# Ten places moved in the queues of a hybrid decoder layer's kernel

### What is the reference?

```python
z = jnp.einsum('bsd,de->bse', rmsnorm(h, norm_g[l]), w_in[l])
(rg_x, rg_gate, fq, fk, fv, ff, f_gate,
 mq, mk, mv, mi, mf, mo, m_gate) = jnp.split(z, splits, axis=-1)
# rglru: conv over 4 steps, gates r and i from two block matmuls, then a scan h = a h + b
y_rg = rglru(rg_x, rg_conv_w[l], rg_conv_b[l], rg_wa[l], rg_ba[l], rg_wx[l], rg_bx[l],
             rg_lambda[l]) * jax.nn.silu(rg_gate)
# softmax attention with a learned decay, 8 heads of 64
y_fox = forgetting_attention(fq, fk, fv, ff, fox_b_f[l], fox_q_g[l], fox_k_g[l]) * jax.nn.silu(f_gate)
# matrix memory, 4 heads of 128, chunks of 128 tokens
y_ml = mlstm(mq, mk, mv, mi, mf, mo, ml_b_i[l], ml_b_f[l]) * jax.nn.silu(m_gate)
h = h + jnp.einsum('bse,ed->bsd', jnp.concatenate([y_rg, y_fox, y_ml], axis=-1), w_out[l])
gate = jax.nn.sigmoid(jnp.einsum('bsd,de->bse', rmsnorm(h, ple_norm_g[l]), w_ple_gate[l]))
h = h + gate * jnp.einsum('bsp,pd->bsd', p[l], w_ple[l])
```

### Which lines change?

Ten places move and no instruction is added or taken away. Step numbers count within a phase or, in the tail, along `beside(i)`. Phase 1: the second half of tile 1's RG gates from step 55 to 57, the spreading of the mLSTM maxima from 58 to 60. Phase 2: the own keys' transposes from 15 to 17 and their scores from 19 to 21, with unit 1's values and keys ahead of the copies that follow them. On ScalarE and VectorE the last chunk of the first mLSTM group and the first two of the second one are split earlier, and in the tail chunk 8's low part. The fox gate's two readings (`gate_parts` on ScalarE) go from 16 to 18, the product after them on VectorE from 18 to 19, the gate's first transposes from 21 to 22.

```diff
--- before.py
+++ after.py
@@ -61,7 +61,7 @@
 HIGH_AT = {0: (2,), 1: (3,), 3: (4,), 4: (5,), 5: (6,), 6: (7,), 8: (8, 9), 12: (10,), 13: (11, 12), 14: (13, 14, 15), 16: (16, 17),
            20: (18, 19, 20, 21, 22), 21: (23,), 24: (24,), 25: (25, 26), 26: (27,), 27: (28,), 29: (29,), 30: (30, 31),
            31: (32,), 32: (33,), 33: (34, 35)}
-LOW_AT = {0: (2,), 1: (3,), 3: (4,), 4: (5,), 7: (6,), 8: (7,), 9: (8,), 10: (9,), 13: (10,), 14: (11, 12, 13), 15: (14,), 17: (15,),
+LOW_AT = {0: (2,), 1: (3,), 3: (4,), 4: (5,), 7: (6,), 8: (7, 8), 10: (9,), 13: (10,), 14: (11, 12, 13), 15: (14,), 17: (15,),
           18: (16, 17), 19: (18, 19), **{n: (n,) for n in range(20, 26)}, 27: (26,), 28: (27, 28), 30: (29, 30), 31: (31,), 32: (32,),
           33: (33, 34), 34: (35,)}
 
@@ -90,7 +90,7 @@
 AV_AT = (19, 24, 29, 32)
 
 MAX_AT = (7, 9, 15, 16, 20, 21, 25, 26)
-GATE_T_AT = (21, 31)
+GATE_T_AT = (22, 31)
 
 EARLY_AT = {14: 0, 24: 1}
 LATE_AT = {33: (2,), 34: (3,), 35: (4, 5)}
@@ -842,8 +842,8 @@
                 36: [lambda: gate_sums()],
                 43: [lambda: gate_maxima()],
                 50: [lambda: rg_gates(1, 0)],
-                55: [lambda: rg_gates(1, 1)],
-                58: [lambda: gate_spread()],
+                57: [lambda: rg_gates(1, 1)],
+                60: [lambda: gate_spread()],
             })
 
             before = [OWN] + list(range(OWN))
@@ -851,8 +851,8 @@
                 8: [lambda: four_transposes(tok, [(s_ot, 1), (s_eb, 1)], s_mqt)],
                 16: [lambda: rg_gates(2, 0)],
                 20: [lambda: rg_gates(2, 1)],
-                15: [lambda: own_k_transposes(0, (s_tr, 1))],
-                19: [lambda: own_scores(0, (s_tr, 1))],
+                17: [lambda: own_k_transposes(0, (s_tr, 1))],
+                21: [lambda: own_scores(0, (s_tr, 1))],
                 23: [lambda: own_part(0, (s_oe, 1))],
                 42: [lambda: rg_gates(3, 0)],
                 48: [lambda: rg_gates(3, 1)],
@@ -1066,6 +1066,7 @@
             rg_conv(2)
             main_hi(KD + 14)
             rg_logs(1)
+            main_hi(KD + 15)
 
             act.wait_ge(s_gd, N_GD)
             af(w_inter[:, :], wi[:, :], ACT.Exp)
@@ -1074,7 +1075,6 @@
             act.wait_ge(s_eb, 1)
             for h in range(ML_H):
                 af(ml_e[:, h, :], ml_e[:, h, :], ACT.Exp, bias=lw[:, h, OWN:NB], scale=-1.0).then_inc(s_ea, 1)
-            main_hi(KD + 15)
             rg_roots(1)
 
 
@@ -1167,8 +1167,8 @@
             act.wait_ge(s_mqt, 1)
             af(ml_qT[:, :, :].rearrange("p h t -> p (h t)"), pT[:, :], ACT.Copy).then_inc(s_tr, 1)
             ml_values(0, 0)
+            ml_values(0, 1)
             own_keys_out(0)
-            ml_values(0, 1)
             rg_sigmoids(2)
             rg_decays(2)
             own_part_out(0)
@@ -1180,13 +1180,13 @@
             squares(pO, s_ou, 2, 0)
             inverse_roots(0)
             ml_values(0, 4)
+            main_hi(*chunks(3, 0, 2))
             rg_sigmoids(3)
             rg_decays(3)
             queries_out()
             ml_values(0, 5)
             rg_logs(3)
             rg_roots(3)
-            main_hi(*chunks(3, 0, 2))
             ml_values(0, 6)
             main_hi(*chunks(3, 2, 6))
             ml_values(0, 7)
@@ -1257,7 +1257,7 @@
                 if i == 11:
                     act.wait_ge(s_og, 2)
                     gate_parts((s_tu, 1), pA0, mg_t, fox_o)
-                if i == 16:
+                if i == 18:
                     act.wait_ge(s_og, 3)
                     gate_parts((s_tu, 2), pA1, fox_g, fox_o)
                 if i == 20:
@@ -1525,8 +1525,8 @@
             rg_conv(2, 0)
             main_lo(KD + 14)
             rg_quotients(1)
+            main_lo(KD + 15)
             rg_input(7)
-            main_lo(KD + 15)
             rg_scan(1)
             col_weights()
             rg_conv(2, 1)
@@ -1621,8 +1621,8 @@
                         ALU.mult, ALU.mult).then_inc(s_md, 1)
 
             ml_keys(0, 0)
+            ml_keys(0, 1)
             weight_scores(0)
-            ml_keys(0, 1)
             rg_gate(2)
             rg_starts(2)
             ml_keys(0, 2)
@@ -1633,11 +1633,11 @@
             rg_scan(2)
             normalise(0, pO, eps_r[:, OWN:OWN + 1])
             ml_keys(0, 4)
+            main_lo(*chunks(3, 0, 2))
             rg_gate(3)
             rg_starts(3)
             ml_keys(0, 5)
             rg_quotients(3)
-            main_lo(*chunks(3, 0, 2))
             ml_keys(0, 6)
             main_lo(*chunks(3, 2, 6))
             ml_keys(0, 7)
@@ -1714,7 +1714,7 @@
                     y_flat = y_rg[:, :, :].rearrange("p c t -> p (c t)")
                     dve.wait_ge(s_rgt, 1)
                     stt(y_flat, y_flat, 0.5, pA0[:, :], ALU.mult, ALU.mult).then_inc(s_yr, 1)
-                if i == 18:
+                if i == 19:
                     dve.wait_ge(s_ot, 7)
                     stt(fox_g[:, :], fox_o[:, :], 1.0, fox_g[:, :], ALU.add, ALU.mult).then_inc(s_og, 1)
                 if i == 21:
```

### Where does the old version spend its time?

The page is one execution under the profiler, slowest core; times in us unless marked ns, Lnnn a source line. Parts: engine busy times, 40 slices in busy tenths (PEclk is TensorE's granted clock), DMA queues, the critical chain, the costliest instruction groups (busy, mean ns, idle before and its releaser), DMA issues. The chain is left out here.

```text
span 374.9 us, 4830 instructions; the slowest of 8 cores (370.8 to 374.9 us)
## 1 busy us (share of the span) xinstructions
PE 358.9 (96%) x1765; PEld 280.2 (75%) x1765; DVE 207.7 (55%) x380; ACT 193.5 (52%) x344; POOL 90.8 (24%) x90
## 2 busy tenths in 40 slices
PE   0999999999999999999999999999999999999995
PEld 0788887668866777777787888888888766667884
DVE  1743470555798954982543112432115779777876
ACT  3655852264837835745911012413417578666675
POOL 0000193832000074610000000267384000222520
PEclk9999999999999999999999999999999999999999
DMA  6989964401110122200510002633240995255941
GB/s 178 319 287 310 283 216 113 140 30 56 28 58 26 36 79 74 68 1 2 184 42 0 0 2 81 206 86 84 72 139 29 271 307 163 74 198 143 270 151 56
DMA packets 24390, 45.55 MB, mean 121 GB/s; under 512 B 2864, under 2 KB 3760, under 8 KB 24368
## 3 DMA queue, kind: packets, MB, share of 16 engines
q1 hardware_dynamic: 23664, 44.57, 39.3%
q10 hardware_dynamic: 704, 0.69, 0.6%
HBM read 44.65 MB, written 0.52 MB: 121 GB/s over the span
## 5 line engine op out<-in xcount | busy, mean ns | idle before, releaser
L480 POOL CAST own_h<-own_raw 128x512 fp32r<-128x512 f32 x40 | 29.2, 731 | 243.7 <-DMA own_raw<-in_w_own 188.8
L494 PE MATMUL pA<-main_h,xh 128*128 128x512 f32 x188 | 78.1, 416 | 1.0 <-DVE main_l L1316 0.8
L496 PE MATMUL pA<-main_h,xl 128*128 128x512 f32 x188 | 73.6, 392 | 0.0
L495 PE MATMUL pA<-main_l,xh 128*128 128x512 f32 x188 | 73.3, 390 | 0.0
L1316 DVE TENSOR_TENSOR main_l<-main_raw,main_h 128x512 fp32r<-128x512 f32 x82 | 57.2, 737 | 8.9 <-ACT main_h L955 8.5
L482 POOL TENSOR_TENSOR own_l<-own_raw,own_h 128x512 fp32r<-128x512 f32 x40 | 55.3, 1382 | 3.2
L955 ACT ACTIVATE main_h<-main_raw 128x512 fp32r<-128x512 f32 x82 | 47.3, 624 | 10.1 <-DMA main_raw<-in_w_all 9.9
L494 PEld LDWEIGHTS pA<-main_h,xh 128*128 128x128 f32 x188 | 35.3, 188 | 9.1 <-DVE main_l L1316 2.4
L496 PEld LDWEIGHTS pA<-main_h,xl 128*128 128x128 f32 x188 | 35.3, 188 | 7.8
L495 PEld LDWEIGHTS pA<-main_l,xh 128*128 128x128 f32 x188 | 35.4, 188 | 6.7 <-issue 0.7
L494 PE MATMUL pA<-xh,main_h 128*128 128x512 f32 x64 | 27.5, 430 | 0.0
(11 more groups left out here) (353 smaller groups left out, 692.9 us busy)
## 6 DMA issues: line engine op xcount, KB each, us to landing
main_raw<-in_w_all SPq DMA_DIRECT2D x40, 256.0 KB, 4.1
own_raw<-in_w_own SPq DMA_DIRECT2D x36, 256.0 KB, 2.7
main_raw<-in_w_out SPq DMA_DIRECT2D x24, 256.0 KB, 4.1
xraw<-in_xT SPq DMA_DIRECT2D x16, 256.0 KB, 8.3
xn<-in_x SPq DMA_DIRECT2D x8, 512.0 KB, 8.6
main_raw<-in_w_own SPq DMA_DIRECT2D x12, 256.0 KB, 5.1
late_raw<-in_w_gate SPq DMA_DIRECT2D x10, 256.0 KB, 6.3
main_raw<-in_w_gate SPq DMA_DIRECT2D x6, 256.0 KB, 7.9
```

The costliest lines, as they stand in the source:

```text
L480: g.tensor_copy(own_h[i][:, :], own_raw[i][:, :]).then_inc(s_oh, 1)
L494: mm(bank, st_h, mv_h, start=first, stop=False)
L495: mm(bank, st_h, mv_l, start=False, stop=False)
L496: return mm(bank, st_l, mv_h, start=False, stop=last)
```

### How fast was the old version?

| | |
|---|---|
| time before, median of 3 | 381.69 us (379.61 to 414.14) |
| profiled execution | 376.78 us, span of its slowest core 374.9 us |
| spans of the 8 cores | 370.8 to 374.9 us, granted clock 0.997 to 1.000 |
| TensorE busy | 358.9 us (96%) |
| TensorE's first wait, for input | 8.6 us |
| VectorE busy | 207.7 us (55%) |
| ScalarE busy | 193.5 us (52%) |
| GpSimd busy | 90.8 us (24%) |

### What did the forecast say?

TensorE was taken to bound the kernel, busy 358.9 of 374.9 us. Terms of 1.0 + 0.3 + 0.6 + 0.3 + 0.8 + 0.3 = 3.3 us, less small new waits, gave 2.8 us off 380.7: 378.0 us, range 375.0 to 381.0.

### What happened to the run time?

The kernel now needs 0.81% more time.

The change made the kernel slower: 383.26 us (median; 381.51 us at the lowest) against 379.89 us for the kernel before, a ratio of 1.0081 with a 95% interval of 1.0051 to 1.0110. Measured again later, with the kernel before at 377.16 us, the changed kernel took 380.13 us, a ratio of 1.0088 (1.0068 to 1.0109). The profiled execution after took 382.43 us, and the span of its slowest core is 380.5 us. Of the nine executions of each kernel in the first measurement one, of 414 to 416 us, ran in a slower state with one die at a lower clock; it is counted in the median and not in the ratio.

What follows compares the result with a forecast made beforehand.

Steps and rivals of the forecast that it cites:

- the first and largest term: Phase 1, RG gates of tile 1 two steps later: TensorE's 1.28 us wait for the convolution goes, about 1.0 us net.
- The last chunk of the first mLSTM group: Split ahead of 1.27 us of exponents: nothing counted, TensorE comes 1.0 us sooner, ScalarE's chain starts about 0.4 us later.
- The own keys' transposes: Phase 2, moved later: 0.3 us gained of TensorE's 0.41 us wait before them.
- The first two splits of the second group: VectorE's two splits ahead of the keys that free the bank, done earlier: 0.6 us gained, the wait at 185.41.
- Chunk 8's low part one place earlier: Tail, chunk 8's split earlier: 0.3 us gained of the 0.53 us wait at 308.42.
- The fox gate's readings and transposes in the tail: Readings behind the copy TensorE waited 1.28 us for: 0.8 us gained; gate's transposes one step later: about 0.3 us.
- The way to the slower side that the prediction named: Moved readings delay exponentials, later gates delay the chunk through ScalarE's queue: new waits of about 1.5 us each, 384 us.

### Why was the prediction wrong?

The prediction was 378.0 us for a kernel before of 380.7 us, 2.8 us faster, with a range of 375.0 to 381.0 us. Measured were 383.26 us and a slowdown of 3.1 us by the ratio (0.0081 of 379.9 us): outside the range, and the other way.

**The step that failed is the first and largest term.** The prediction took the RG gates' second half from step 55 to 57 as 1.4 us of other matmuls for TensorE to do while VectorE finished the convolution, and counted 1.0 us gained. Of those two steps only the first could run. A phase has units of eight steps, step 56 opens the last unit, and the last unit needs the bank of unit 5, which VectorE empties only after the convolution and three splits. At step 55 the gates were the work that filled the wait for this bank. The trace of the kernel before had shown it: the first weight load of step 56, at 115.32 us behind the gates and step 55, still waited 0.16 us for `zx`, the multiply that empties the bank. Behind the boundary the gates leave a wait of 2.6 us on every core, and then have to be done besides.

**This is the main cause of the measured outcome.** With the gates and the spreading back at 55 and 58 and all other moves kept, the kernel took 375.5 us, 0.5% under the kernel before (377.4 us). With those two moves alone on the kernel before it took 380.7 us, 0.9% over it. With the gates at 56, one step ahead of where the change has them, it took 375.6 us against 380.1 us. And with the gates at 57 but the bank emptied ahead of the convolution it took 375.7 us. So it takes both, the gates behind the boundary and the bank freed late.

**The gain of 1.0 us was not there either.** With the gates at step 56 their wait for the convolution fell from 0.85 to 0.16 us, and the stretch of TensorE's queue from the gate columns (of the mLSTM and fox gates, some 28 us ahead of the RG gates) to the transposes of the own queries stayed 45.1 us. The gates start when the convolution is done, 28.4 us into the stretch in both kernels. From their first result to its copy for the own queries ScalarE has some 14 us of work with 0.5 us of idle time in it, and that copy starts at 43.5 us in both. The prediction used this chain when it priced the last chunk's move, and not for the gates.

**The cost grew by the clock.** The prediction had no term for it. Behind the 2.6 us without matmuls the granted clock fell to 0.5, which is 1.2 GHz, on six of eight cores in the first profile after, and stayed there for a stretch of about 3 us; the two cores without the fall came to the own queries 1.6 us sooner (47.8 us for the same stretch against some 49.4 us, 45.1 us before). So 2.7 us of a loss of 4.3 us in the traces is the wait with what follows it, and 1.6 us the clock. What follows it runs through ScalarE: on a core with the fall ScalarE reads the gates' first result 4.3 us later than before the change, and the copy for the own queries starts 4.3 us later; without the fall it is 3.1 and 2.7 us. The Trainium skill (TensorE: Matmul & The Clock Gate, Part 1) says that an idle TensorE is put back to 1.2 GHz until it has been busy again. The traces of the six cores agree with that; the two others passed the same wait at full clock.

The other steps:

- The last chunk of the first mLSTM group, split ahead of the exponents: the prediction gave it nothing, since TensorE would only wait elsewhere. That held. With the gates put back the 0.90 us wait for the chunk was gone, a new one of 0.8 us for the own queries' copy (`tok`) on ScalarE came right behind the chunk's step, and the stretch took 45.1 us, as before. The reason given, a later start of ScalarE's chain, was not what did it there: ScalarE came to that copy at the same time as before, 43.5 us into the stretch in both traces, and the chunk's wait had only covered it.
- The own keys' transposes, 0.3 us predicted: from the own queries' transposes to those of the fox queries the median over the cores went from 40.0 to 39.8 us, a gain of 0.2 us.
- The first two splits of the second group, 0.6 us predicted: from there to the transposes of the mLSTM's output it went from 129.1 to 128.7 us with the gates put back, 0.4 us, and the wait of 0.61 us is gone from the trace of the changed kernel.
- Chunk 8's low part one place earlier, 0.3 us predicted: nothing. The weight load's wait is 0.7 us instead of 0.5, the matmul's is 0.3 us in both, and the way across it takes 11.2 us in both traces.
- The fox gate's readings and transposes in the tail, 0.8 and 0.3 us predicted: 0.8 us together (45.3 to 44.5 us from the RG gate's transposes to the end of the tail). The wait of 1.28 us is 0.43 us, which is the whole of the 0.8 us; moving the transposes gained nothing, as there a wait of 0.2 us before is gone and one of 0.5 us for `foxT` is new.

From first to last mark these come to 1.3 us in the traces and 2.0 us in the timed runs, where 2.3 us had been predicted for them. Three of these terms came out, in whole or by two thirds (the readings, the own keys, the two splits), and two gained nothing (chunk 8's part, the gate's transposes); the sign came from the gates.

The way to the slower side that the prediction named, late readings and a late start of the gates that runs through ScalarE's full queue, for 384 us, came near the time in part by luck. Readings moved late cost nothing. The gates' late start did run through ScalarE's queue, but what made it late is the wait for the bank and the clock behind it, which the prediction did not name; with the bank emptied early the gates at 57 started 0.6 us late, and a wait of 1.1 us for the own queries' copy stood in a kernel that was 0.5% faster than before.

### What carries over to other kernels?

A wait in front of an instruction says what that instruction lacks, not that the engine could do the next one. Before moving work later past a wait, look at what the items it passes need: here the passed step opened a new accumulation bank, and a residual wait of 0.16 us for it, one step behind the moved work, was the sign that the work was a filler. If a filler is to go later, free first what the next item needs; moving one VectorE multiply ahead of a convolution turned a loss of 0.8% or 0.9% into a gain of 0.5%. Look also at what the moved work feeds: if its result goes into the full queue of another engine, as here ScalarE's, a wait taken back in front of it gains nothing behind that queue. And a single hole like this one, of 2.6 us in a TensorE that is otherwise always busy, should be priced with a stretch at half clock behind it: that came on 19 of 24 cores here.

### What was not expected of the hardware?

The same hole does not cost the same on every core. In the three profiles with it (the change twice, the gates alone) it was 2.5 to 2.6 us on each core, and 19 of 24 cores ran a stretch at a clock of 0.5 behind it, 5 did not; the price is 1.6 us (49.4 less 47.8 us).

In the first profile of the changed kernel six cores also had stretches of 5 to 16 us at a clock of 0.81. Windows of 25 us on core 2, from 180 us on, and on core 0 of the same die show it (the granted clock is the column before the DMA share):

```profile
180.00:205.00 25.00, 25.00 (x112) 21.07 (x111) 12.36 (x24) 11.50 (x21) 0.00 (x0) 0.89 0.27 85
```

```profile
180.00:205.00 25.00, 25.00 (x123) 20.50 (x122) 12.26 (x23) 9.76 (x18) 0.00 (x0) 1.00 0.29 85
```

On the other die all four cores show it in that place. These are cores 5 and 7, each by its own clock:

```profile
189.00:193.00 4.00, 4.00 (x19) 3.39 (x19) 2.70 (x6) 2.15 (x4) 0.00 (x0) 0.81 0.56 212
```

```profile
189.00:193.00 4.00, 4.00 (x17) 3.33 (x16) 1.88 (x5) 1.90 (x4) 0.00 (x0) 0.81 0.86 234
```

The stretches come in pairs of neighbouring cores, 2 and 3, 4 and 5, 6 and 7, at the same place and for the same length in both: near 188 to 190 us on all six cores, near 364 to 368 us on cores 4 to 7, and before 50 us on cores 6 and 7 alone.

The Trainium skill (TensorE: Matmul & The Clock Gate, Part 1) states a peak-current limit that takes a whole die to 13/16 of the clock and holds it while three or more cores run dense matmuls. Here eight cores run them for some 360 us and the measurement differs: the level of 0.81 appears, but for 5 to 16 us at a time, on two cores of one die and on two or four of the other, in this profile and in none of the others, and apart from these and the stretches at 0.5 all else ran at 1.00.
